# Two attention mixers run as one sequence of units, with four scores placed ahead of the last gate group

## What was changed

Mixers A and C become one phase "AC", so that the first scores of C follow the last of A with no drain. The first four scores are issued before the last feature group of `cg`, and their bounds and exponentials come before that group's gate work. The probability buffer has five slots instead of three and lies over the weight staging buffer, so output unit o1 is loaded only after the last transposes of AC. The sink column is written by GpSimd, two units ahead. `tb` multiplies 224 columns. In run 0 TensorE waits for the negated bias table ahead of the second unit instead of the first, and VectorE makes the table before it splits the second unit's weights.

```diff
+PHASES = ("AC", "B")
+def ac_units(s):
+    return a_units(s) + c_units(s)
+EARLY = 4
+P_SLOTS = 5
...
-                pAC = sb("pAC", [P, 3, 385], F32, st2)
+        pAC = w_stage[:, :, :, :].rearrange("p h k n -> p (h k n)")[:, 0:P_SLOTS * 385].rearrange("p (u n) -> p u n", n=385)
...
+                    for n, (c, j) in enumerate(order):
+                        if u == "cg" and n == len(order) - 1:
+                            for i, a in enumerate(ac_units(s)[:EARLY]):
+                                uses.take(("S", s, a, 0), i % 4)
+                        if u == "cg" and n >= len(order) - 2:
+                            uses.take((u, s, j, c), 7 if n == len(order) - 2 else 6)
...
@@ tensor, in_token
-                    products((u, s, t), ps[:, 0:UW], None,
-                             [p for k in range(KC) for p in ((xh[:, k], w_hi[:, slot, k, :]), (xh[:, k], w_lo[:, slot, k, :]),
-                                                             (xl[:, k], w_hi[:, slot, k, :]))])
+                    n = TOKEN_UNITS[u][1]
+                    products((u, s, t), ps[:, 0:n], None,
+                             [p for k in range(KC) for p in ((xh[:, k], w_hi[:, slot, k, 0:n]), (xh[:, k], w_lo[:, slot, k, 0:n]),
+                                                             (xl[:, k], w_hi[:, slot, k, 0:n]))])
@@ tensor
                 if s == 0:
                     pe.wait_ge(pre_const, 16 * 5)
-                    nc.tensor.matmul(bank[0][0:A_HEADS, :], t5_sb, onehot, start=True, stop=True).then_inc(pre_mm, 1)
-                    pe.wait_ge(pre_neg, 1)
+                    nc.tensor.matmul(bank[3][0:A_HEADS, :], t5_sb, onehot, start=True, stop=True).then_inc(pre_mm, 1)
+
+                def first_scores(n):
+                    if n == len(feature_order(s, "cg")) - 1:
+                        for u in ("aq1", "ak"):
+                            wait_read(pe, last_use(s, u))
+                        for i in range(EARLY):
+                            score(s, i, units_of("AC", s)[i])
 
                 for i, u in enumerate(IN_UNITS):
                     for hf in range(2):
                         pe.wait_ge(w_split[hf], split_no[s, u])
+                    if s == 0 and i == 1:
+                        pe.wait_ge(pre_neg, 1)
...
-                        in_feature(s, i, u, rest_of_x if i == 0 else None)
-                for ph in "ACB":
+                        in_feature(s, i, u, {"ck": rest_of_x, "cg": first_scores}.get(u))
+                for ph in PHASES:
...
                     for kind, i, *hf in pe_steps(ph, s):
+                        if kind == "S" and ph == "AC" and i < EARLY:
+                            continue
+                        if kind == "V" and ph == "AC" and 2 * i == len(a_units(s)):
+                            pe.wait_ge(vwin_loaded, 16 * 16 * (s + 1))
@@ scalar
+                            if key == last_feature(s, "cg"):
+                                for n in range(EARLY):
+                                    exp_unit(s, n, units_of("AC", s)[n])
                             ps = wait_full(act, key)
@@ scalar, exp_unit
+                    if u[0] == "A":
+                        act.wait_ge(sink_put, sink_no[s, u])
@@ vector, bound_scores
-                if i >= 3:
-                    wait_full(dve, ("PT", s, units_of(u[0], s)[i - 3], 0))
+                if i >= P_SLOTS:
+                    wait_full(dve, ("PT", s, units_of("AC", s)[i - P_SLOTS], 0))
...
-                    nc.vector.tensor_copy(pAC[:, i % 3, n:n + 1], nsink[:, A_HEADS * (s // 2) + h:A_HEADS * (s // 2) + h + 1]).then_inc(score_done, 1)
@@ vector, start of run 0
-                split_low(dve, s, 1, 1)
+                    split_low(dve, s, 1, 1)
                 if s == 0:
                     dve.wait_ge(pre_mm, 1)
-                    nc.vector.scalar_tensor_tensor(out=t5_neg[:, :], in0=bank[0][0:A_HEADS, :], scalar=-1.0, in1=pen,
+                    nc.vector.scalar_tensor_tensor(out=t5_neg[:, :], in0=bank[3][0:A_HEADS, :], scalar=-1.0, in1=pen,
                                                    op0=ALU.mult, op1=ALU.add).then_inc(pre_neg, 1)
+                    split_low(dve, s, 1, 1)
@@ vector, gates
+                            if key == last_feature(s, "cg"):
+                                dve.wait_ge(biasA0_loaded, 16)
+                                for hf in range(2):
+                                    dve.wait_ge(w_split[hf], split_no[s, "o0"])
+                                for n in range(EARLY):
+                                    bound_scores(s, n, units_of("AC", s)[n])
@@ gpsimd
+                def sink_column(i):
+                    _, _, kv, t = U[i]
+                    n, h = key_tiles(U[i], s) * P, A_HEADS * (s // 2) + 4 * kv + t
+                    if i >= P_SLOTS:
+                        wait_full(pool, ("PT", s, U[i - P_SLOTS], 0))
+                    nc.gpsimd.tensor_copy(pAC[:, i % P_SLOTS, n:n + 1], nsink[:, h:h + 1]).then_inc(sink_put, 1)
...
+                for i in range(-2, len(U) + 3):
                     if i >= 6 and (i - 6) % 4 == 0:
-                        spread_rinv(s, "C", (i - 6) // 4)
+                        spread_rinv(s, "AC", (i - 6) // 4)
+                    if i + 2 < len(U):
+                        (sink_column if U[i + 2][0] == "A" else window_bias)(i + 2)
@@ sync
-                for i in range(len(IN_UNITS), len(IN_UNITS) + 2):
-                    load_unit(s, i, 0)
-                    load_unit(s, i, 1)
+                load_unit(s, len(IN_UNITS), 0)
+                load_unit(s, len(IN_UNITS), 1)
...
+                wait_full(sp, ("PT", s, units_of("AC", s)[-1], 0))
+                load_unit(s, len(IN_UNITS) + 1, 0)
+                load_unit(s, len(IN_UNITS) + 1, 1)
```

More of the change, by code:

```diff
@@ L115, in b_units @@
     return [("B", qt, h) for qt in range(NTILES[s]) for h in range(B_HEADS)]
+PHASES = ("AC", "B")
+def ac_units(s):
+    return a_units(s) + c_units(s)
 def units_of(phase, s):
-    return {"A": a_units, "C": c_units, "B": b_units}[phase](s)
+    return {"AC": ac_units, "B": b_units}[phase](s)
 def key_tiles(u, s):
@@ L318, in encoder_kernel @@
                 else:
-                    for c, j in feature_order(s, u):
-                        take_mm((u, s, j, c))
+                    order = feature_order(s, u)
+                    for n, (c, j) in enumerate(order):
[4 more added lines that the diff above has]
+                            uses.take((u, s, j, c), 7 if n == len(order) - 2 else 6)
+                        else:
+                            take_mm((u, s, j, c))
             half_no = o_no = 0
-            for ph in "ACB":
+            for ph in PHASES:
                 if ph == "B":
@@ L339, in encoder_kernel @@
                             uses.take(("S", s, U[i], c), S_WIDE[i % 2][c])
-                    elif kind == "S":
+                    elif kind == "S" and not (ph == "AC" and i < EARLY):
                         uses.take(("S", s, U[i], 0), i % 4)
@@ L357, in encoder_kernel @@
         unit_index = {}
-        half_list = [[x for ph in "ACB" for x in halves(s, ph)] for s in range(RUNS)]
+        half_list = [[x for ph in PHASES for x in halves(s, ph)] for s in range(RUNS)]
         for s in range(RUNS):
             half_index.update({(s, x): n for n, x in enumerate(half_list[s])})
-            unit_index.update({(s, x): n % STAT_COLS for n, x in enumerate(x for ph in "ACB" for x in units_of(ph, s))})
+            unit_index.update({(s, x): n % STAT_COLS for n, x in enumerate(x for ph in PHASES for x in units_of(ph, s))})
         def copied_by_act(s, u, hf):
             return half_index[s, (u, hf)] % 2 == 0
-        all_units = [(s, u) for s in range(RUNS) for ph in "ACB" for u in units_of(ph, s)]
-        all_groups = [(s, ph, g) for s in range(RUNS) for ph in "ACB" for g in range(len(units_of(ph, s)) // 4)]
+        all_units = [(s, u) for s in range(RUNS) for ph in PHASES for u in units_of(ph, s)]
+        all_groups = [(s, ph, g) for s in range(RUNS) for ph in PHASES for g in range(len(units_of(ph, s)) // 4)]
         bank_full = [sem(f"bank{b}_full") for b in range(8)]
@@ L385, in encoder_kernel @@
         cv_stored, vwin_loaded, bw_loaded = sem("cv_stored"), sem("vwin_loaded"), sem("bw_loaded")
-        biasC_done = sem("biasC_done")
+        biasC_done, sink_put = sem("biasC_done"), sem("sink_put")
         score_done = sem("score_done")
@@ L409, in encoder_kernel @@
         score_no = probs_no
-        pt_act_no = Numbered([(s, h) for s in range(RUNS) for ph in "ACB" for h in halves(s, ph) if copied_by_act(s, *h)])
-        pt_dve_no = Numbered([(s, h) for s in range(RUNS) for ph in "ACB" for h in halves(s, ph) if not copied_by_act(s, *h)])
+        pt_act_no = Numbered([(s, h) for s in range(RUNS) for ph in PHASES for h in halves(s, ph) if copied_by_act(s, *h)])
+        pt_dve_no = Numbered([(s, h) for s in range(RUNS) for ph in PHASES for h in halves(s, ph) if not copied_by_act(s, *h)])
```

(61 more changed lines are left out.)

## What the kernel has to compute

```python
def encoder_layer(x, ...):
    h = x @ w_in
    (a_q, a_k, a_v, a_g, b_cq, b_ckv, b_kr, b_g, c_q, c_k, c_v, c_g) = jnp.split(h, split_at, axis=-1)
    oa = window_attn(a_q, a_k, a_v, sink, t5_table) * silu(a_g)      # 8 heads, +-128 tokens, sink logit
    ob = mla(b_cq, b_ckv, b_kr, ...) * silu(b_g)                     # 4 heads, dense, latent q and kv
    oc = neighborhood_attn(c_q, c_k, c_v, rpb) * silu(c_g)           # 4 heads, 8x16 window on a 64-wide grid
    o = jnp.concatenate([oa, ob, oc], axis=-1) @ w_out
    return layer_norm(DEEPNORM_ALPHA * x + o, ln_g, ln_b)

# window_attn, one query block
s = where(valid, q k^T * HEAD_DIM**-0.5 + bias, NEG)
p = softmax(concatenate([s, sink]))[..., :-1]
o = p @ v
```

## Baseline

| | before |
|---|---|
| median of 3 runs | 1938.62 us (1937.54 to 1939.48) |
| profiled execution | 1935.7 us, span 1933.9 us |
| PE busy | 1830.6 us, 95% of the span |
| DVE / ACT / POOL busy | 957.2 / 787.9 / 433.6 us |
| chain that ended last | PE 87%, DVE 7%, ACT 3% |
| idle of PE before L565 for DVE hT L1095 | 7.8 us, once |

### One profiled run, no edit

How to read it: one execution, slowest core, us unless ns; L and a number is a source line. 1 busy time by engine, 2 the same in 40 slices (tenths; PEclk the granted TensorE clock), 3 DMA queues, 4 the chain that set the end, 5 groups by cost and what they waited for, 6 DMA issues and landing times.

```text
span 1933.9 us, 31986 instructions
## 1 busy us (share of the span) xinstructions
PE 1830.6 (95%) x12530; PEld 1482.0 (77%) x12530; DVE 957.2 (49%) x2247; ACT 787.9 (41%) x1675; POOL 433.6 (22%) x491
## 2 busy tenths in 40 slices
PE   3999988999999998999989999999999999989996
PEld 2896578889986664889979865888898766578896
DVE  4365654311425875555452475460133287555636
ACT  3344653321124666443142366342112266644512
POOL 3352402310110062001152213140111103500103
PEclk9999999999999999999999999999999999989998
DMA  6666134221126020006145350621212151000222
GB/s 205 208 214 193 26 120 120 76 66 44 45 66 156 9 62 0 1 2 197 45 147 192 103 149 1 202 82 55 66 45 66 49 138 38 25 1 2 84 70 87
DMA packets 148163, 167.15 MB, mean 86 GB/s; under 512 B 18304, under 2 KB 134400, under 8 KB 147504
## 3 DMA queue, kind: packets, MB, share of 16 engines
q1 hardware_dynamic: 146080, 158.75, 27.4%
q0 software_dynamic: 1152, 4.19, 0.5%
q10 hardware_dynamic: 784, 2.16, 0.3%
HBM read 143.00 MB, written 32.65 MB: 91 GB/s over the span
## 4 chain that ended last, share of the span: by engine, by line
PE 87%; DVE 7%; ACT 3%; issue 1%; POOL 1%; DMA 1%; SPq 0%; DVEq 0%; ACTq 0%
PE psum L565 64%; PE psum L685 8%; PE psum L655 8%; PE psum L637 5%; DVE nmax L1025 2%; PE psum L696 1%; DVE pt_sb L1050 1%; ACT pAC L809 1%; DVE x_lo L1016 1%; DVE qB_lo L1182 1%; POOL gT L1249 0%; DMA qA<-x_prompt 0%; PE psum L575 0%; ACT qB_hi L931 0%; PE psum L551 0%
## 5 line engine op out<-in xcount | busy, mean ns | idle before, releaser
L565 PE MATMUL psum<-w_hi,x_hi 128*128 128x256 f32 x1344 | 379.9, 283 | 8.8 <-DVE x_lo L1205 6.7
L565 PE MATMUL psum<-w_hi,x_lo 128*128 128x256 f32 x1344 | 381.0, 284 | 0.0
L565 PE MATMUL psum<-w_lo,x_hi 128*128 128x256 f32 x1344 | 380.6, 283 | 0.0
L565 PE MATMUL psum<-x_hi,w_hi 128*128 128x512 f32 x816 | 325.8, 399 | 10.4 <-DVE hT L1095 7.8
L565 PE MATMUL psum<-x_lo,w_hi 128*128 128x512 f32 x816 | 325.2, 399 | 0.0
L565 PE MATMUL psum<-x_hi,w_lo 128*128 128x512 f32 x816 | 325.2, 398 | 0.0
L456 POOL TENSOR_TENSOR w_lo<-w_stage,w_hi 128x1024 fp32r<-128x1024 f32 (+1 forms) x83 | 164.3, 1990 | 651.1 <-ACT w_hi L839 651.0
L456 DVE TENSOR_TENSOR w_lo<-w_stage,w_hi 128x1024 fp32r<-128x1024 f32 (+1 forms) x77 | 141.4, 1852 | 323.4 <-ACT w_hi L839 323.4
L565 PEld LDWEIGHTS psum<-w_hi,x_hi 128*128 128x128 f32 x1344 | 255.7, 190 | 10.4 <-issue 10.2
L565 PEld LDWEIGHTS psum<-w_lo,x_hi 128*128 128x128 f32 x1344 | 254.4, 189 | 0.2
L565 PEld LDWEIGHTS psum<-w_hi,x_lo 128*128 128x128 f32 x1344 | 253.7, 189 | 0.0
(11 more groups left out here) (141 smaller groups left out, 2651.7 us busy)
## 6 DMA issues: line engine op xcount, KB each, us to landing
w_stage<-w_in SPq DMA_DIRECT2D x48, 512.0 KB, 4.6
w_stage<-w_in SPq DMA_DIRECT2D x88, 256.0 KB, 3.4
toep<-rpb_tile SPq DMA_DIRECT2D x12, 1152.0 KB, 15.0
rpb_tile<-rpb_col SPq DMA_DIRECT2D x48, 192.0 KB
hT<-y SPq DMA_DIRECT2D x18, 512.0 KB, 12.0
y<-hT SPq DMA_DIRECT2D x18, 512.0 KB, 2.7
w_stage<-w_out SPq DMA_DIRECT2D x32, 256.0 KB, 4.1
w_stage<-w_out SPq DMA_DIRECT2D x16, 512.0 KB, 5.0
```

The source lines that it names most:

```text
L565: last = nc.tensor.matmul(out, w, x, start=(n == 0 and part != 1), stop=(n == len(pairs) - 1 and part != 0))
```

## Expected

TensorE was taken to bound the kernel almost everywhere, at 87% of the chain that ended last. Four gains summed to 30 us, less about 1 for switches: 1938.6 - 29 = 1910 us, range 1901 to 1923.

## Measured

Run time went down by 1.1%.

| | before | after |
|---|---|---|
| median | 1938.08 us (1935.98 to 1939.48, 4 runs) | 1915.82 us (1914.88 to 1918.17, 4 runs) |
| profiled span | 1933.9 us | 1913.1 us |
| PE / DVE / POOL busy | 1830.6 / 957.2 / 433.6 us | 1821.9 / 940.6 / 467.6 us |
| granted clock of the profiled run | 0.989 | 0.985 |

The ratio is 0.9891, with a 95% interval from 0.9874 to 0.9909: 22.3 us faster. The forecast was 1910 us, in a range from 1901 to 1923.

The account below looks back on a forecast made before the run.

Parts of the forecast that it names:

- The start of A: First scores to first values of mixer A take 6.9 us for about 4.0 us of work; 2.5 us saved per run, 10 us.
- The drain of A and fill of C: Last full transposes of A to steady values of C: 8.6 us for about 6.3 of work; one sequence saves 9 us.
- The 224-column unit: In the token unit, 576 matmuls lose an eighth of their columns, at most 15 ns each; 7 us of at most 8.6.
- The feared other side: 224-column fp32r matmuls might run at the plain f32 rate, adding about 160 us, so 2075 us; chance of slower 0.16.
- The start: TensorE waits 7.8 us for the negated bias table; 4 us saved, as the third unit's weights still load behind its stores.
- The sink column on GpSimd: In mixers A and C, moving the sink column from VectorE to GpSimd saves only in the fills; no separate size given.
- Late loading of the output unit: Loading the second output unit late hides behind mixer B; no cost was counted for it.
- The 1 us for added switches: A cost of about 1 us for the added switches, taken off the 30 us sum of gains.

Follow-up runs that it names:

- the kernel with fillers: The changed kernel with small identity transposes, results unread, put into TensorE's waits in the preparation of mixer B: 1912.44 us, ratio 0.9862.

## Afterwards

### Why the prediction was right, and which of its steps missed

**The main cause.** The kernel became faster because TensorE, which is busy for 95% of the span and makes up 87% of the chain that ended last, lost 25.6 us of waits and work at the full clock: 7.7 us at the start of the program, 4.8 us in the unit of 224 columns, 5.5 us by scores that are ready before mixer A starts, and 7.6 us by running A and C as one sequence. The terms were read between the same instructions of the traces. Run again on another chip beside the kernel before, the changed kernel took 1913.4 against 1939.1 us, 25.7 us less. That the two numbers agree so well is in part luck: the term of the start changes from one execution to the next, as said below.

**Why the first measurement shows 22.3 us.** In the first two traces, stretches that the change does not touch were 7.8 us longer net in the changed kernel, 1.0 us of it in B and most of the rest where the granted clock stood at its half level. Against that, the half clock lay over the start of A in two passes of the kernel before, which is worth 3.0 us. So the traces differ by 25.6 + 3.0 - 7.8 = 20.8 us, and the medians of four executions by 22.3 us. The half clock took 29.0 us of the profiled run after and 20.7 us before (22.2 and 15.4 us up to the last matmul; behind it there is nothing that it could slow). On a chip that ran both kernels the mean granted clocks were 0.9855 in 4 executions and 0.9854 in 7. So most of that part was the draw of single executions, not the change. The Trainium skill, page "TensorE: Matmul & The Clock Gate", section "What's actually happening", says that the activity window behind the gate is free-running and does not restart with a kernel. The traces agree with it: behind the same instructions and the same waits, the start of B in the fourth pass lost 5.1 us before and nothing after, and 5.0 us in a second trace of the changed kernel.

**The start of A, the step that missed most.** The forecast took 10 us for four scores placed ahead of the last gate group: 6.9 us from first scores to first values, for 4.0 us of work. With the early scores undone alone, the stretch was 1.4 us longer in each of the four passes, 5.5 us in all. The 6.9 us were read in a pass where the clock fell in the middle of them: the window over it was granted 0.80.

```profile
601.50:608.50 7.00, 5.49 (x25) 2.60 (x25) 4.43 (x18) 4.35 (x13) 0.00 (x0) 0.80 0.78 174
```

The kernel with only its start changed has the same instructions there at the full clock, and took 5.7 us from 598.71 to 604.37 us. So more than one microsecond of the supposed wait was half clock. And two waits of 0.26 us stay, because the copies of the second pair stand behind the gate passes; the forecast had named ScalarE's. One gain was not in the forecast: in the three kernels without early scores the half clock fell on 4 of 12 starts of A, in the five traces with them on none of 20.

**The drain of A and fill of C.** The forecast was 9 us, four times 2.3, read in the first pass and taken for all four. At the full clock the stretch of A and C became 2.2 us shorter in the passes of 512 tokens and 1.6 us in those of 1024, 7.6 us in all, beside what the early scores give. The mechanism was right: from the last values of A to the first values of C it was 4.9 and 5.7 us before and is 1.6 and 2.1 us after, an unbroken series of scores, transposes and values. The share of the single sequence, of the five probability slots and of the sink column on GpSimd in the 7.6 us was not measured apart.

**The 224-column unit.** The forecast was 7 us, of at most 8.6. It gave 4.8: 576 matmuls at 8.3 ns each, where an eighth of 120 ns would be 15 ns. With the unit put back to 256 columns, the token stretches went from 33.8 and 67.5 us to 34.6 and 69.1. A 224-column matmul starts every 111 ns; in the kernel with fillers, 128-column transposes with a weight load each start every 110 ns. I read that as the weight load setting the pace already at 224 columns; no run isolates it. The feared other side, that a narrower fp32r matmul falls to the rate of the plain f32 ones and costs 160 us, did not come: its mean duration is 275 ns, against 283 ns at 256 columns.

**The start.** The forecast took 4 of the 7.8 us that TensorE waited for the bias table, since the third unit's weights come no earlier. That is so: their load is issued at 47.3 us before and at 47.9 and 47.5 us in two traces after. Yet in the compared traces the first token unit started 7.7 us earlier, and with the start changed alone the median fell by 7.4 us (interval 3.7 to 9.3 us). What the forecast left out is the first unit itself. In the trace of the kernel before it took 14.1 us, as its first matmuls, right behind the wait of 7.8 us, start 0.43 us apart; with the new start it took 11.3 to 13.0 us, with 0.23 us between matmuls from the first on where it was 11.3. On the other side, in four of seven traces with the new start the third unit waited 1.9 to 3.5 us, and each time the clock fell to its half level there, so that this unit took 12.8 us and not 11.3; in the three with waits of 0.8 us or less it did not fall. So the first token unit started 5.0 to 8.4 us earlier than in the one trace of the kernel before, 6.5 us in the mean of the six traces with this start as it is. The forecast was too low, but by less than the first pair of traces says. And the change has taken a thin place out at the start of A and put one in here.

**What held.** The sink column on GpSimd moved almost no end: between first and last values of A, steady pairs take 2.24 to 2.68 us in both kernels. Late loading of the output unit hid behind B: in the first pass its load was issued at 215 us, and ScalarE first read it at 270 us, behind B. The 1 us for added switches did not show. The range held, but also because the misses have both signs: three terms were too high by 8 us together, one too low by 2 to 4, and the first measurement came out 3 us below the 25.6 us.

### What to carry to other kernels

Cut both traces at the same instructions and compare stretch by stretch, with the granted clock beside each: in the stretches at full clock each term of a change of 1% came out to 0.1 us, where medians of four runs leave 3 us open. A stretch that waits for a load, as the start here, needs several traces: it differed by 3.5 us between them. Read a wait only from a window with full clock, or take it from an undisturbed occurrence of the same place. Keeping TensorE busy through a thin stretch does hold the clock, but it pays only where the filler is shorter than the wait it goes into: here the clock's gain and 6.3 us of delay nearly cancelled.

### What the runs showed of the hardware that I had not expected

- The half clock is a matter of chance and of place. It took 13.1 us (with fillers), 19.5, 20.7, 26.3, 28.1, 29.0, 31.4 and 35.3 us of profiled runs of nearly the same program, and nearly always around the same thin places: the start of A without early scores, the start of B, the transposes between two passes, the start of the output projection, the late third unit and the tail, where 5.3 to 6.8 us of it cost nothing. The kernel before lay up to 10.1 us apart from one execution to the next on one chip (1932.58 to 1942.69 us).
- Some 50 small transposes in each pass of 1024 tokens and 36 in each of 512 lifted the granted clock from 0.985 to 0.993. The four executions lay within 2.8 us, against 6.6 us for the four of the changed kernel beside them; four are too few to call that narrower.
- A half-clock stretch costs less than its length says: at the start of B in the passes of 1024 tokens, 4.9 us lost by the clock made the stretch 3.3 us longer (121.0 against 117.7). I take it that part of it falls into waits; no run shows that.
- The very start runs slow too, outside these sums: in both compared traces the first matmuls start 0.43 us apart (40.26 to 40.69 us before, 32.70 to 33.13 us after), as at the half clock elsewhere, and the record of the granted clock begins only behind them, at 45.9 and 35.7 us. In the second trace of the changed kernel it begins at 30.3 us, and no matmul of the first unit is slow.
- Narrowing this fp32r matmul by an eighth shortened it by a fourteenth only (120 to 111 ns by starts).
